# Order of the sliding and selected attention units inside a segment of a hybrid decoder layer

## The diff under test

In every segment with `tg > 0` the eight units come in the order w0, w1, s0, w2, s1, w3, s2, s3 (w sliding, s selected, the digit is the head) instead of w0 to w3 and then s0 to s3. Where `tg` is 0 the order is as before. The job "n", the transposes of the block choice, is inserted at place 1 of the segment's job list instead of place 2 where `tg > 0`. The steps, their banks and the jobs are otherwise the same ones.

```diff
@@ -150,10 +150,15 @@
         compressed(-1, 0, hl, hl % 2)
     for G in range(16):
         tg = G % 4
-        for hl in range(4):
-            add(G, "w", G, hl, [(-1,), (0,), (-4, 1), (-3, 2), (-2, 3)] if tg else [(0,), (1, 3), (2,)])
-        for hl in range(4):
-            add(G, "s", G, hl, [(r,) for r in range(-4 * tg, 1)] + [(1, 3), (2,)], G + 1 if G < 15 else None)
+
+        order = [("w", 0), ("w", 1), ("s", 0), ("w", 2), ("s", 1), ("w", 3), ("s", 2), ("s", 3)]
+        if tg == 0:
+            order.sort(key=lambda kh: kh[0] == "s")
+        for kind, hl in order:
+            if kind == "w":
+                add(G, "w", G, hl, [(-1,), (0,), (-4, 1), (-3, 2), (-2, 3)] if tg else [(0,), (1, 3), (2,)])
+            else:
+                add(G, "s", G, hl, [(r,) for r in range(-4 * tg, 1)] + [(1, 3), (2,)], G + 1 if G < 15 else None)
     return segs
 
 
@@ -187,7 +192,7 @@
             jobs.insert(len(jobs) // 3, ("z", G, 0))
         else:
             jobs += [("z", G, 0), ("z", G, 1)]
-        jobs.insert(2, ("n", G, 0))
+        jobs.insert(1 if tg else 2, ("n", G, 0))
         if G:
             jobs.insert((len(jobs) * 6) // 7, ("o", G - 1, 0))
         by_seg[G] = jobs
```

## What the kernel has to compute

```python
h = rmsnorm(x, norm_w)
(h_a, b_a, c_a, z_a, q, k_c, v_c, k_s, v_s, k_w, v_w, g_nsa, z_b, g_mix) = split(h @ w_in)
y_a = short_conv_mixer(h_a, b_a, c_a, z_a, conv_w, conv_b) @ w_proj_a
# compressed branch: 127 blocks of 32 keys, stride 16
p_cmp = masked_softmax(q @ kc.T - slopes * dist_c, dist_c >= 0);  o_cmp = p_cmp @ vc
# selected branch: the 8 best of 32 blocks of 64 keys, chosen by p_cmp summed over the 4 heads of a group
imp = einsum('bgrtc,cj->bgtj', p_cmp, overlap);  top_idx = top_k(forced_or(imp), 8)
o_slc = softmax over the keys of the chosen blocks (causal, ALiBi)
o_win = softmax over the last 512 keys (causal, ALiBi)
o_b = gate_c * o_cmp + gate_s * o_slc + gate_w * o_win
y_b = (o_b * silu(z_b)) @ w_proj_b
g = sigmoid(g_mix)
out = rmsnorm(x + (g[0] * y_a + g[1] * y_b) @ w_out, final_norm_w)
```

## Where the time went without the edit

| what | us |
|---|---|
| three runs | 1142.49, 1146.51, 1236.21 (median 1146.51) |
| profiled execution, its time | 1145.71 |
| profiled execution, span of the slowest core | 1144.7 |
| spans of the cores | 1136.0 to 1144.7 |
| TensorE busy | 1088.5 (95%) |
| ScalarE busy | 682.7 (60%) |
| VectorE busy | 577.8 (50%) |
| GpSimd busy | 277.6 (24%) |
| mean granted TensorE clock of the cores | 0.994 to 0.999 |

### Profiler output for the unedited kernel

How to read it: one execution, slowest core, us unless ns; L and a number is a source line. 1 busy time by engine, 2 the same in 40 slices (tenths; PEclk the granted TensorE clock), 3 DMA queues, 4 the chain that set the end, 5 groups by cost and what they waited for, 6 DMA issues and landing times.

```text
span 1144.7 us, 29296 instructions; the slowest of 8 cores (1136.0 to 1144.7 us)
## 1 busy us (share of the span) xinstructions
PE 1088.5 (95%) x10248; PEld 648.1 (57%) x10248; DVE 577.8 (50%) x1220; ACT 682.7 (60%) x1309; POOL 277.6 (24%) x333
## 2 busy tenths in 40 slices
PE   3799999999999999989999999999999999999997
PEld 1357666665666665666666566666554444444443
DVE  2736465544557454465455457565543233633236
ACT  3953677777767877767787776777772111421113
POOL 0200244050450513055325036260507000000000
PEclk9999999999999999999999999999999999999999
DMA  9970400012110200131020007211306922820006
GB/s 229 236 125 3 73 15 22 18 32 44 40 35 26 44 21 7 44 60 37 21 52 13 11 21 126 57 27 41 103 20 163 190 62 78 273 92 1 1 1 221
DMA packets 39496, 76.77 MB, mean 67 GB/s; under 512 B 4915, under 2 KB 24115, under 8 KB 39099
## 3 DMA queue, kind: packets, MB, share of 16 engines
q0 software_dynamic: 10224, 27.41, 14.4%
q1 hardware_dynamic: 29131, 47.48, 13.3%
HBM read 85.52 MB, written 16.78 MB: 89 GB/s over the span
## 4 chain that ended last, share of the span: by engine, by line
PE 89%; issue 3%; DMA 2%; DVE 2%; ACT 2%; SPq 1%; DVEq 0%; ACTq 0%; POOLq 0%
PE psb L690 19%; PE psb L502 19%; PE psb L585 13%; PE psb L612 9%; PE psb L455 8%; PE psb L663 5%; PE psb L476 5%; PE psb L588 2%; PE psb L464 2%; DMA s_xt<-x 2%; PE psb L574 1%; PE psb L606 1%; PE psb L591 1%; ACT s_Pb L795 1%; PE psb L557 1%
## 5 line engine op out<-in xcount | busy, mean ns | idle before, releaser
L795 ACT ACTIVATE s_Pb<-psb 128x512 bf16<-128x512 f32 (+1 forms) x864 | 462.5, 578 | 188.4 <-PE psb L589 96.0
L502 PE MATMUL psb<-s_hT,s_wc 128*128 128x512 bf16 x1024 | 262.6, 378 | 0.0
L612 PEld LDWEIGHTS psb<-s_V,s_Pb 128*128 128x128 bf16 x3296 | 189.9, 97 | 120.2 <-issue 18.2
L612 PE MATMUL psb<-s_V,s_Pb 128*128 128x65 bf16 x3296 | 240.0, 193 | 8.0 <-ACT s_Pb L795 6.9
L585 PE MATMUL psb<-s_Q,s_KS 104*128 104x512 bf16 (+3 forms) x576 | 191.4, 346 | 1.8 <-DVE s_Q L888 1.8
L1099 POOL TENSOR_TENSOR s_prod<-s_O_st,s_coef 128x768 f32<-128x768 f32 x64 | 96.0, 1500 | 321.1 <-DVE s_coef L986 321.1
L502 PEld LDWEIGHTS psb<-s_hT,s_wc 128*128 128x128 bf16 x1024 | 91.9, 97 | 82.1 <-issue 1.8
L455 PE MATMUL psb<-s_hT,s_wa 128*128 128x512 bf16 x512 | 127.8, 382 | 10.5 <-DVE s_hT L913 7.4
L690 PE MATMUL psb<-s_hT,s_wt 128*128 128x512 bf16 x512 | 122.4, 382 | 2.2 <-DVE s_O_st L975 2.2
L975 DVE COPY s_O_st<-psb 128x260 f32<-128x260 f32 x128 | 54.5, 426 | 92.7 <-PE psb L612 84.0
L585 PE MATMUL psb<-s_Q,s_KW 104*128 104x384 bf16 (+2 forms) x384 | 100.3, 287 | 0.0
(11 more groups left out here) (125 smaller groups left out, 1554.6 us busy)
## 6 DMA issues: line engine op xcount, KB each, us to landing
s_xt<-x SPq DMA_DIRECT2D x16, 512.0 KB, 17.9
s_wc<-w_conv POOLq DMA_DIRECT2D x32, 256.0 KB, 6.4
s_wt<-w_tail POOLq DMA_DIRECT2D x16, 512.0 KB, 18.6
s_xr<-x SPq DMA_DIRECT2D x16, 512.0 KB, 5.4
out<-s_os SPq DMA_DIRECT2D x16, 512.0 KB, 3.5
s_wa<-w_att POOLq DMA_DIRECT2D x14, 512.0 KB, 9.7
scr_a<-s_oas SPq DMA_DIRECT2D x32, 128.0 KB, 1.8
scr_b<-s_obs SPq DMA_DIRECT2D x16, 256.0 KB, 2.2
```

The costliest lines, as they stand in the source:

```text
L502: mm = tensor.matmul(bank[:, :], wc[s][:, k, :], hT[:, k, tcols(j.b)], start=(k == 0), stop=(k == 7))
L612: mm = tensor.matmul(acc[:, i * 65:(i + 1) * 65], P[:, at:at + 128], V2s[s.g % 2][:, p.kt, vb, :], start=(s.first and p.off == 0 and i == ...
L795: scalar.activation(P[:, 0:s.width], bank[:, 0:s.width], AF.Exp).then_inc(s_exp, 1)
```

## Measured

The kernel needs nearly the same time, 0.4% more.

The changed kernel takes 1149.0 us (median) against 1144.8 us for the kernel before; the ratio is 1.004, with a 95% interval of 1.003 to 1.005. That is slower by 3.4 to 5.7 us, a small loss, clear of the noise. The forecast was a small gain, 1143 us. (Some executions of either kernel, three of the changed one's eleven, are in a slower state of the chip, 1233 us and more; the ratio compares the others.)

The account below looks back on a forecast made before the run. The prediction took TensorE to bound the attention. Gains of 2.4 us (accumulator wait) and 1 us (exponentials), less 1.2 us for late selection rows, gave 2 us off some 1144.5 us: forecast 1143 us, range 1136 to 1151.

Parts of the forecast that it names:

- TensorE bounds the attention and its waits, about 14 us, are all there is to win.: Attention: TensorE's waits for exponentials, accumulator copies, selection rows and gated output, about 14 us of 1144.7, cap any gain.
- two stretches: First head group: 45 us and 63 us stretches, taken as second and fourth quarter, with TensorE busy 43.76 and 59.30 us.
- The accumulator wait may halve, 2.4 us won.: Attention: TensorE's wait for copies that free an accumulator may shrink by half, from 4.8 to about 2.4 us.
- The exponentials' wait shrinks by 1 us.: Attention: TensorE's 6.9 us wait for ScalarE's exponentials may shrink a little, by 1 us; ScalarE's load per step hardly evens out.
- The selection rows come some 2.5 us before they are needed, at most 0.1 us lost per segment.: First selected unit, ten steps in: rows three steps ahead; VectorE backlog may cost 0.1 us in each of 12 segments, 1.2 us.
- The other side: Twelve segments: VectorE late with selection rows, TensorE stands 0.9 us each, costing 11 us, giving 1153 us; no separate chance given.
- the two gains: Attention: 2.4 us from the accumulator wait and 1 us from the wait for the exponentials.
- The forecast of no change beyond 2%: Whole kernel time: within 2% given 0.93, faster by over 2% 0.03, slower by over 2% 0.04.

## Afterwards

### Why the forecast of a small gain was wrong

**Main cause, outright.** The changed kernel is 0.4% slower (1149.0 against 1144.8 us, interval 0.3 to 0.5%); 3.1 us of that are in the attention, which grew from 750.7 to 753.8 us between its first and its last exponential. The attention is 16 segments, each one quarter of the queries for one of four head groups; the first quarters (segments 0, 4, 8, 12) keep their order, the others are changed. A step is a score matmul group on TensorE, an exponential on ScalarE and, later, the matmuls with V. A stall is TensorE's time between the starts of two matmuls beyond what the first needs. The loss is two waits in the first dozen steps of the changed segments.

1. *ScalarE's Q copies*, 2.0 us net over segments 1 to 11. Each Q projection leaves PSUM by two ScalarE copies, 1.2 us together, in front of the next exponential. The transposes n, moved ahead, push the second Q projection back by two steps (from step 8 to step 10 in third and fourth quarters), so that the kernel has a stall after the first Q projection and one after the second. Behind the first, the place of four projection matmuls of 215 ns is now taken by the four transposes of 56 ns, so TensorE has less work to cover the copies. In the third quarters they are 0.19 + 0.80 us for one of 1.18 us, in the fourth 0.19 + 0.62 us for one of 0.32. In the second they are 0.32 for 0.16 us, some half of what those segments lost; the rest of it, some 0.4 us over three segments, was not traced. Shown by taking one of the two copies to VectorE: those segments became 7.0 us shorter in the changed kernel and 3.5 us in the kernel before, and what had been a loss of 2.0 us between the two became a gain of 1.5. Shown also by moving the second Q projection to the middle of the segment: the stall went with it, to step 33 or 41, and was 0.80 us there; nothing was won.
2. *Selection rows too late for the new first selected unit*, 1.1 us in segments 13 and 14. TensorE stands for 0.46 and 0.59 us until VectorE has written them. Shown by the waits of those places, which are absent with the old order, also where the transposes alone are moved ahead (44.66 and 50.63 us against 44.65 and 50.60 before).

How the loss divides between the two edits: moving only the transposes made the attention 0.9 us longer, and the order on top of that 2.2 us. Half of the 2.2 us is the row wait; most of the rest is the third quarters (51.44 to 51.75 us), where the second pair of Q copies falls on selected steps, one score matmul of 0.22 us and four V matmuls, rather than on sliding steps with their mask matmuls: 0.80 us of stall against 0.55.

**Point by point.**

- *"TensorE bounds the attention and its waits, about 14 us, are all there is to win."* Right in kind; the upper bound was low. Measured by the starts of its matmuls (what stands over the median for the same shape, from 50 ns up, core 3) TensorE's stalls in the attention are 34.7 us before and 37.6 us after, more than twice the listed idle time, and they differ by 2.9 us, where the listed waits (14.4 and 15.1 us) differ by 0.7. I also took two stretches for segments that they were not.
- *"The accumulator wait may halve, 2.4 us won."* This is the step that failed first, and it held more than the whole forecast gain of 2 us. The wait stayed at 4.8 us, five times, in every kernel of this study. All five are in first quarters (2.3 us in segment 4, 2.3 in segment 8, 0.2 in segment 12), where the diff changes nothing. The gain was credited without looking whether the wait lay inside the reach of the change. Two of the five stand in the stretch that I read as a fourth quarter (kernel before, core 5, 263 to 326 us of the span):

```profile
PE psb L606 <- DVE s_O_st L975: 2.3, 2, 1.3
```

- *"The exponentials' wait shrinks by 1 us."* It rose from 6.9 to 7.1 us by the list. I counted exponentials per step, which do not change, and left out what else ScalarE does at that place: the Q copies. Nor did I see that the moved job shifts every job behind it; I costed its transposes alone.
- *"The selection rows come some 2.5 us before they are needed, at most 0.1 us lost per segment."* The lead was too large and the spread wrong: in the changed ones of segments 1 to 11 the rows were there 0.4 to 1.1 us ahead on core 3 and cost nothing, in segments 13 and 14 they cost 0.5 and 0.6 us. Two things were missing. VectorE had 1.1 us of other work ahead of the copies in segment 14, and the row copy took 0.96 us there and 1.09 in segment 13, not the 0.35 of its median, beside a GpSimd multiplication. By these durations either alone would have been harmless in segment 14 (an estimate; no run takes one away).
- *The other side, all twelve segments at 0.9 us, 1153 us:* the mechanism was real, but in two segments only, at 0.5 and 0.6 us. Its sum was also off: 11 us on top of some 1144.5 are 1155 us, and 1152 with the two gains taken off.
- The forecast of no change beyond 2% and the range of 1136 to 1151 us held the time; the sign did not.

**What stays open.** The device time rose by 3.4 to 5.7 us, the attention by 3.1. Before the attention both kernels run the same instructions; its first exponential came at 98.2 to 102.5 us (eight cores) before and 99.2 to 105.7 us after, and at 102.0 to 106.0 us in the kernel whose first selected unit starts at step 15 and whose ratio is 1.0004. In the profiled runs the granted clock fell to half, for 3 to 7 us, at about 81 to 84 us of the span on four cores of the changed kernel, on one of the kernel before and on all eight of that other kernel. TensorE's longest idle stretch at or just before that place, ahead of the gate matmuls, was 1.3 to 3.8 us on those four cores and 2.1 us on the one, 2.7 to 3.8 us on the eight, and at most 1.6 us on the other cores of the two kernels. So the later start of the attention goes with this idle stretch, in instructions that the diff does not touch. I have no run that shows whether it is chance, and the difference of some 1 us outside the attention is not explained. Nor was the new order run with short Q copies and the transposes at place 1: by the lengths of the segments it would be 0.9 us shorter than the kernel before with short copies, an estimate (753.8 less 7.0 against 747.7 us).

### What to carry to other kernels

When a job is moved in a list that fills a busy engine, price the jobs behind it too: look at which long copies of the draining engine now stand ahead of the next exponential, and how many microseconds of matmuls cover them. Ask of every wait that is to shrink whether it lies in a segment that the change touches, by bounds taken from the trace. And try first to split a pair of copies, for whose end the busy engine waits, over two engines: here that gave 0.28% in the kernel before, and moving the pair about gave nothing.

### What the runs showed of the hardware

VectorE's row copy (32x512, bf16 to bf16, both in SBUF) took 278 ns at its fastest and 285 in the median, but 960 ns in segment 14, 808 of them beside GpSimd's multiplication, and up to 1591 ns (1459 beside GpSimd):

```profile
L893 DVE COPY s_Q<-s_selT x64: 278/285/1591, 115.3 to 840.4; 32x512 bf16<-32x512 bf16 x64
```

By the Trainium skill, "SBUF — State Buffer", section "SBUF: two separate sides", a VectorE operation in a two-port mode and a GpSimd operation lock one shared port pair: whichever starts first holds it for its whole instruction, and the other is blocked. The trace agrees in the order of starts and in the size, and no run here shows the mode of the copy. Of the 64 copies on core 3 of the changed kernel, 24 lasted over 330 ns. Each of these met a GpSimd operation on two tensors that had started before it, and ended 144 to 152 ns after that operation did. Seven copies started 17 to 133 ns before such an operation and took 278 to 286 ns, and there it was the GpSimd operation that grew, to 852 ns at most where some 725 are usual. Two copies beside GpSimd's instruction that issues the load of weights took 284 ns. The kernel before has one copy, on core 3, that started 12 ns after such an operation and still took 279 ns.
